# Down and output projections half by half of the columns, with each first half normalized beside the second

**Trace summary.** How to read it: one execution, slowest core, us unless ns; L and a number is a source line. 1 busy time by engine, 2 the same in 40 slices (tenths; PEclk the granted TensorE clock), 3 DMA queues, 4 the chain that set the end, 5 groups by cost and what they waited for, 6 DMA issues and landing times. The chain is left out here.

```text
span 1487.3 us, 27099 instructions
## 1 busy us (share of the span) xinstructions
PE 1405.3 (94%) x10150; PEld 1216.6 (82%) x10150; DVE 556.1 (37%) x1102; ACT 417.2 (28%) x622; POOL 193.6 (13%) x309
## 2 busy tenths in 40 slices
PE   6999999999999999999997768999899999999995
PEld 6999999999987647777773445567699999999994
DVE  3332323322251338893112446452533333322224
ACT  4333333212241231100131001340734343322223
POOL 0000000033213102212113212102500000000011
PEclk9999999999999989999998978999999999999998
DMA  5222222233322328888365744501022222223221
GB/s 190 84 86 84 85 85 84 68 115 106 94 67 75 103 73 261 261 267 265 133 220 188 244 149 170 194 6 57 29 85 85 85 86 93 89 68 90 87 80 60
DMA packets 65352, 176.76 MB, mean 119 GB/s; under 512 B 9681, under 2 KB 13778, under 8 KB 65042
## 3 DMA queue, kind: packets, MB, share of 16 engines
q1 hardware_dynamic: 49874, 131.30, 27.1%
q0 software_dynamic: 14560, 40.96, 8.4%
q10 hardware_dynamic: 864, 3.80, 0.7%
HBM read 169.00 MB, written 7.02 MB: 118 GB/s over the span
## 5 line engine op out<-in xcount | busy, mean ns | idle before, releaser
L365 PE MATMUL ps<-x_high,w_high 128*128 128x280 f32 (+1 forms) x1408 | 413.9, 294 | 17.8 <-DVE x_low L1078 10.6
L365 PE MATMUL ps<-x_high,w_low 128*128 128x280 f32 (+1 forms) x1408 | 411.0, 292 | 0.0
L365 PE MATMUL ps<-x_low,w_high 128*128 128x280 f32 (+1 forms) x1408 | 410.9, 292 | 0.0
L1072 DVE TENSOR_TENSOR w_low<-wring,w_high 128x1024 fp32r<-128x1024 f32 (+1 forms) x136 | 163.0, 1199 | 508.5 <-ACT w_high L839 508.4
L365 PEld LDWEIGHTS ps<-x_high,w_high 128*128 128x128 f32 x1408 | 267.9, 190 | 22.8 <-issue 13.6
L365 PEld LDWEIGHTS ps<-x_low,w_high 128*128 128x128 f32 x1408 | 268.0, 190 | 0.0
L365 PEld LDWEIGHTS ps<-x_high,w_low 128*128 128x128 f32 x1408 | 267.4, 190 | 0.0
L365 PE MATMUL ps<-xbuf,wring 128*128 128x280 f32 x1056 | 262.6, 405 | 1.2 <-ACT aux L839 0.9
L839 ACT ACTIVATE w_high<-wring 128x1024 fp32r<-128x1024 f32 (+1 forms) x136 | 140.7, 1035 | 423.7 <-PE ps L365 422.7
L365 PEld LDWEIGHTS ps<-xbuf,wring 128*128 128x128 f32 x1056 | 197.5, 191 | 58.3 <-issue 9.2
L365 PE MATMUL ps<-h_high,w_low 128*128 128x280 f32 (+1 forms) x704 | 203.8, 289 | 0.0
(11 more groups left out here) (190 smaller groups left out, 1184.5 us busy)
## 6 DMA issues: line engine op xcount, KB each, us to landing
wring<-in_wg SPq DMA_DIRECT2D x44, 512.0 KB, 3.4
wring<-in_wu SPq DMA_DIRECT2D x44, 512.0 KB, 3.4
wring<-in_w_in SPq DMA_DIRECT2D x33, 512.0 KB, 4.1
wring<-in_wd SPq DMA_DIRECT2D x32, 512.0 KB, 3.5
dring<-in_k_pool POOLq DMA_DIRECT2D x64, 256.0 KB, 4.5
dring<-in_k_pool SPq DMA_DIRECT2D x64, 256.0 KB, 3.9
dring<-in_v_pool POOLq DMA_DIRECT2D x64, 256.0 KB, 4.3
dring<-in_v_pool SPq DMA_DIRECT2D x64, 256.0 KB, 3.9
```

The costliest lines, as they stand in the source:

```text
L365: return nc.tensor.matmul(out, lhs, rhs, start=start, stop=stop, **kw)
L1072: v.tensor_tensor(wl[:, to, 0:n], w4[:, s, 0:n], wh[:, to, 0:n].bitcast(F32), ALU.subtract) \
```

**Timings so far.**

| what | before |
|---|---|
| median of 3 runs | 1487.87 us (1487.46 to 1488.2) |
| the profiled execution, its span | 1489.0 us, 1487.3 us |
| PE busy, weight load busy | 1405.3 us (94%), 1216.6 us (82%) |
| VectorE, ScalarE, GpSimd busy | 556.1 us, 417.2 us, 193.6 us |
| mean granted TensorE clock | 0.972 |
| ScalarE rounds the last two blocks of x | from 13.79 us on |
| DMA from 4 to 16 us after the start | 415 to 425 GB/s |
| DMA in the second down projection (1350 to 1455 us) | 82 GB/s |
| stores of y at the end | issued over 1471.11 to 1485.53 us |

**Computes.**

```python
def _layernorm(x, g, b):
    xf = x.astype(jnp.float32)
    mu = jnp.mean(xf, axis=-1, keepdims=True)
    var = jnp.mean(jnp.square(xf - mu), axis=-1, keepdims=True)
    return ((xf - mu) * lax.rsqrt(var + LN_EPS) * g.astype(jnp.float32) + b.astype(jnp.float32)).astype(x.dtype)

def _swiglu(x, wg, wu, wd):
    return (jax.nn.silu(x @ wg) * (x @ wu)) @ wd

def _macaron_layer(x, mixer, f1g, f1u, f1d, ln1g, ln1b, ln2g, ln2b, f2g, f2u, f2d, ln3g, ln3b):
    x = _layernorm(ALPHA * x + 0.5 * _swiglu(x, f1g, f1u, f1d), ln1g, ln1b)
    m, st = mixer(x)
    x = _layernorm(ALPHA * x + m, ln2g, ln2b)
    x = _layernorm(ALPHA * x + 0.5 * _swiglu(x, f2g, f2u, f2d), ln3g, ln3b)
    return x, st
```

**Patch.** The down projections of both feed-forward parts go over the eight output tiles twice, once for each half of the columns, and load and split the weight chunks in each pass. The output projection also makes one half of all tiles, then the other, with its weights kept. While the second half is multiplied, the first is centred, squared, scaled and, as far as it goes, multiplied by its gain. For the first half of normalizations 0 and 2 GpSimd squares and adds up, so that TensorE makes one mean matmul for the sum and one for the squares. In normalization 1 VectorE writes `x` (`gained`) and ScalarE only `x_high`. The squares lie in `acc`, whose table GpSimd loads later; the constants are loaded after the first roundings. The first input projection tiles and the first tile of the second feed-forward part have the second half's mean and squares between their parts. Removed bodies that stand in the kernel above are left out here.

```diff
-FF_W = [FT // 2 + KT] * 3 + [FT // 2]
+FF_W = [FT // 2 + 2 * KT] * 3 + [FT // 2]
...
-        def squares(n, a, d):
-            buf, at = (dring, 0) if n == 1 else (scr, 2 * T)
-            at += (4 * a + d % 4) * HALF
-            return buf[:, at:at + HW[n > 0]]
+        def squares(d, m):
+            return acc[:, (d % 4) * HALF:(d % 4) * HALF + HW[m]]
+        def summed(n, a):
+            return n != 1 and a == 0
+        def sq_at(i):
+            return sum(1 if summed(*divmod(j, 2)) else KT for j in range(i))
+        def sum_at(i):
+            return sum(KT - 1 if summed(*divmod(j, 2)) else KT - 2 for j in range(i))
...
-                for s in range(3):
-                    down_chunk(s, wds[m][0])
-                with loop(sp, KT - 1, [(f, 1) for f in free[:3]]) as i:
-                    for s in range(3):
-                        down_chunk(s, wds[m][bass.ds(i + 1, 1)].rearrange("a p n -> (a p) n"))
+                for a in range(2):
+                    with loop(sp, KT, [(f, 1) for f in free[:3]]) as i:
+                        for s in range(3):
+                            down_chunk(s, wds[m][bass.ds(i, 1)].rearrange("a p n -> (a p) n"))
...
+                if m == 0:
+                    for a in range(2):
+                        for up in range(2):
+                            if a == 0:
+                                pe.wait_ge(sem("wl_done"), wl_done.up())
+                            last = wide_split(m, 2 * up, up, xh, xl, parts=(a,), ready=None if up or a else 0)
+                            if a:
+                                last.then_inc(sem(f"w_free{up}"), 1)
+                else:
+                    pe.wait_ge(sem("wl_done"), wl_done.up())
+                    wide_split(m, 0, 0, xh, xl, parts=(0,), ready=KT)
+                    norm_mean(1, 1)
+                    norm_var(1, 1)
+                    pe.wait_ge(sem("wl_done"), wl_done.up())
+                    wide_split(m, 2, 1, xh, xl, parts=(0,))
+                    for k in range(KT):
+                        pe.wait_ge(sem("xl_done"), 2 * KT + k + 1)
+                        for up in range(2):
+                            for j, (w_, x_) in enumerate(((wh, xh), (wh, xl), (wl, xh))):
+                                last = mm(ps[:, 4 * up + 1, 0:HW[m]], w_[:, up, k * P:(k + 1) * P], x_[:, k, cols(1, m)],
+                                          k + j == 0, k == KT - 1 and j == 2)
+                            if k == KT - 1:
+                                last.then_inc(sem(f"w_free{up}"), 1)
                 tile(1)
                 with loop(pe, FT // 2 - 1, [(wl_done, 4), (hdone, 2)]):
                     for j in range(2):
                         tile(j)
                 pe.wait_ge(sem("h_done"), 1 + FT * (m + 1))
                 pe.wait_ge(sem("hl_done"), FT * m + 16)
-                rdone.n = 2 * (KT + 1) * m
+                rdone.n = 4 * KT * m
+                def down(a, j):
+                    pe.wait_ge(sem("r_done"), rdone.up())
+                    for s in range(3):
+                        if s == 2:
+                            pe.wait_ge(sem("hl_done"), FT * (m + 1))
+                        pe.wait_ge(sem("wl_done"), wl_done.up())
+                        wide_split(m, j, (j + s) % 2, hh, hl, 8 * s, DOWN[s] // P, FT, parts=(a,)).then_inc(sem(f"w_free{s}"), 1)
                 with loop(pe, KT // 2, [(wl_done, 6), (rdone, 2)]):
                     for j in range(2):
...
+                        down(0, j)
+                down(1, 0)
+                norm_mean(2 * m, 0)
+                down(1, 1)
+                down(1, 0)
+                down(1, 1)
+                norm_var(2 * m, 0)
+                with loop(pe, KT // 4, [(wl_done, 6), (rdone, 2)]):
+                    for j in range(2):
+                        down(1, j)
+            def norm_mean(n, a):
+                m = int(n > 0)
                 if n == 0:
                     pe.wait_ge(sem("cst_in"), 16)
-                pe.wait_ge(sem("sum_done"), (KT - 2) * (n + 1))
+                pe.wait_ge(sem("sum_done"), sum_at(2 * n + a + 1))
+                last = mm(ps[:, 4 + a, 0:HW[m]], c("mean"), rsum_t[:, cols(a, m)], True, summed(n, a))
+                if not summed(n, a):
+                    pe.wait_ge(sem("r_done"), 2 + KT * (2 * n + a + 1))
+                    last = mm(ps[:, 4 + a, 0:HW[m]], c("mean"), rs[n][:, KT - 1, cols(a, m)], False, True)
+                last.then_inc(sem("mean_full"), 1)
+            def norm_var(n, a):
                 m = int(n > 0)
...
+                if summed(n, a):
+                    pe.wait_ge(sem("sq_done"), sq_at(2 * n) + 1)
+                    mm(ps[:, 6 + a, 0:HW[m]], c("mean"), squares(3, m)).then_inc(sem("sq_free"), 1)
+                    return
+                for d in range(KT):
+                    pe.wait_ge(sem("sq_done"), sq_at(2 * n + a) + d + 1)
+                    mm(ps[:, 6 + a, 0:HW[m]], c("mean"), squares(d, m), d == 0, d == KT - 1).then_inc(sem("sq_free"), 1)
...
+                    elif t == 0:
+                        norm_mean(0, 1)
+                    elif t == 1:
+                        norm_var(0, 1)
...
-            for d in range(KT):
-                pe.wait_ge(sem("r_done"), KT + 1 + d + 1)
-                for a in range(2):
+            for a in range(2):
+                for d in range(KT):
+                    pe.wait_ge(sem("r_done"), KT * (2 + a) + d + 1)
                     for k in range(4):
                         last = mm(ps[:, 2 * (d % 2) + a, 0:HW[1]], out_weight(d)[:, k * P:(k + 1) * P], mix[:, k, cols(a, 1)],
                                   k == 0, k == 3)
-                last.then_inc(sem(f"w_free{d}" if d < 4 else "wo_done"), 1)
-            norm(1)
+                    last.then_inc(sem(f"w_free{d}" if a and d < 4 else "wo_done"), 1)
+                    if a:
+                        if d == 0:
+                            norm_mean(1, 0)
+                        elif d == 3:
+                            norm_var(1, 0)
             ffn(1)
+            for part in (norm_mean, norm_var):
+                part(2, 1)
...
-            act.dma_start(cst[:, :], consts).then_inc(sem("cst_in"), 16)
-            act.dma_start(acc[:, :], acc_tab).then_inc(sem("acc_in"), 16)
...
-                def output(j, more=True):
+                def output(a, j, more=True):
                     for s in range(3):
                         w = frees[s]
                         act.wait_ge(w.sem, w.up())
                         if more or s == 0:
                             nxt = (s + 2) % 3
                             weight_high(nxt, (j + s) % 2, DOWN[nxt])
-                    if more:
-                        ev(halves(s_buf[:, j, live(m)]), pair(j, m), scale=0.5).then_inc(sem("y_done"), 1)
-                    else:
-                        for a in range(2):
-                            ev(s_buf[:, j, cols(a, m)], ps[:, 2 * j + a, 0:HW[m]], scale=0.5).then_inc(sem("y_done"), 1)
+                    ev(s_buf[:, j, cols(a, m)], ps[:, 2 * j + a, 0:HW[m]], scale=0.5).then_inc(sem("y_done"), 1)
                 hdone = Tally(sem("h_done"), 2 + FT * m)
                 with loop(act, FT // 2 - 1, [(w, 1) for w in frees] + [(w, 16) for w in w_in_t] + [(hdone, 2)]) as i:
...
                     hidden(i * 2 + 1, 1)
                 hidden(FT - 2, 0)
                 hidden(FT - 1, 1, True)
...
+                with loop(act, KT // 2, [(w, 2) for w in frees[:3]] + [(w, 32) for w in w_in_t[:3]]):
+                    output(0, 0)
+                    output(0, 1)
+                for d in range(KT):
+                    output(1, d % 2, d < KT - 1)
+                    if d == 3:
+                        norm_std(2 * m, 0)
+                    if d in (5, 6):
+                        norm_out(2 * m, 0, range(4 * (d - 5), 4 * (d - 4)))
+            def norm_squares(n, a):
                 r, m = rs[n], int(n > 0)
+                for d in range(KT):
+                    act.wait_ge(sem("c_done"), KT * (2 * n + a) + d + 1)
+                    act.wait_ge(sem("sq_free"), sq_at(2 * n + a) + d + 1)
+                    ev(squares(d, m), r[:, d, cols(a, m)], ACT.Square).then_inc(sem("sq_done"), 1)
+            def norm_std(n, a):
+                m = int(n > 0)
                 if n == 0:
                     act.wait_ge(sem("cst_in"), 16)
...
+                act.wait_ge(sem("sq_free"), 4 + sq_at(2 * n + a + 1))
+                ev(rstd[:, cols(a, m)], ps[:, 6 + a, 0:HW[m]], ACT.Sqrt, bias=c("eps")).then_inc(sem("std_done"), 1)
+            def norm_out(n, a, ds=range(KT)):
+                r, m = rs[n], int(n > 0)
+                for d in ds:
+                    act.wait_ge(sem("n_done"), KT * (2 * n + a) + d + 1)
+                    gain = dict(scale=lng[:, 2 * n, d:d + 1], bias=lng[:, 2 * n + 1, d:d + 1])
+                    if n == 1:
```

(156 more changed lines are left out.)

22 lines of the change are left out of this document (2 added, 20 removed).

**Forecast.** It took TensorE in the projections and chains of small operations in the three normalizations as bounds: 1487.9 + 29 (refills) + 2 (VectorE delays) - 19.5 (gains) = 1499.4 us; predicted 1499 us, range 1485 to 1509, slower 0.83.

**After the run.** Run time went up by 2.7%.

| | before | after |
|---|---|---|
| median of 4 runs beside each other | 1487.66 us | 1526.12 us (1525.4 to 1530.83) |
| ratio, 95% interval | 1 | 1.0272 [1.0255, 1.0289] |
| profiled execution, its span | 1489.0, 1487.3 us | 1526.55, 1524.7 us |
| PE busy | 1405.3 us | 1409.2 us |
| mean granted TensorE clock | 0.972 | 0.968 |

What follows compares the result with a forecast made beforehand.

Steps and rivals of the forecast that it cites:

- GpSimd as the producer of the first half's mean: Down projections: the prediction has no term for GpSimd; it counts only VectorE's normalization work, some 2 us.
- normalization 1: Second normalization: one half's chain hides beside the output projection, the second half's waits mid-tile; 5 us gained.
- the refill: Down projections: a 6.2 us slot refill has only 5.25 us; 0.85 to 0.95 us per half tile, 29 us lost.
- Work of the normalization between the splits: Down projections: the first half's subtractions, reciprocal and products on VectorE delay the splits; some 2 us lost.
- Normalization 0 and the tail: After the first down projection about 5.5 us of work remains, 6 us gained; third normalization's single chain and store, 6 to 7.
- Constants out of the start: Kernel start: moving the constants out of the crowded start gains 1 to 2 us.
- The other side: Down projections: refills overlap better, a half tile loses 0.3 us, 10 us in all; about 1479 us; faster 0.1.

**Why the prediction was wrong.**

It said slower, which was right, and 1499 us, which was 27 us short: of the loss of 38 us it had 11.5. The step that failed is a term that it put at nothing, GpSimd as the producer of the first half's mean (15.3 us). Beside it stand normalization 1, forecast as a gain of 5 us and measured as a loss of 3.6, and the refill, 5.4 us short.

**The main cause of the measured outcome.** Running the down projections half by half makes each loaded chunk of 1024 columns serve 3.0 us of matmuls instead of 6, while its load (3.5 us from issue to landing), rounding (1.06) and low part (1.23) stay. The refill no longer fits behind TensorE. With only this put into the kernel before, the time went from 1488.02 to 1516.41 us, and the two down projections grew by 17.1 and 17.3 us. In the changed kernel they grew by 32.9 and 19.0 us together with what follows; everything else gave back 14.5 us.

**Refill of a slot: mechanism right, size short.** The forecast was 0.85 to 0.95 us per half tile, 29 us in all; measured alone it was 1.07 us, 34.4 us in all. It followed one path: TensorE frees the ring slot, load, rounding, low part, 6.2 us. That is the path that binds in the changed kernel: where ScalarE rounds the first chunk of a tile, at 1379.92 us for one, it waits for the load, and the `w_high` slot has been free for 0.6 us:

```profile
1379.92 1.06 ACT L887 ACTIVATE w_high<-wring 128x1024 fp32r<-128x1024 f32 x1 [2.78 <-DMA wring<-in_wd]
```

So the term was right in kind, and what makes the missing 0.12 to 0.22 us per half tile wasn't taken apart; beside GpSimd's page loads, in the first down projection, the loads took 3.7 us and not 3.5.

With the loads issued as soon as VectorE had split the slot's last chunk, the second down projection lost 10.8 of its 19.0 us and no more, and half tiles stayed at 8.7 us. Then a second path binds: `w_high` has two slots, and a 1024 chunk whose slot comes free as the 768 chunk begins has 2.25 us for about 2.7 us of rounding, low part and handovers. Chunks of 1024, 896 and 896 on top brought half tiles to 8.35 us in the first pass. This path was to be had from the trace before: low parts of 1.23 us behind roundings of 1.06 are 2.3 us without any handover, against a chunk of 2.25. The longer wait for the load hid it.

The Trainium skill, "DMA: Bandwidth & Descriptors", section "Rules for kernel authors", says to issue a transfer early and wait for it late, so that its fixed setup cost overlaps. The traces agree that an early issue hides a load: released by the split instead of by the matmuls, the same loads took 10.8 us less of the second down projection. How much of their 3.5 us is a fixed cost no run here shows.

**A first half's mean that waits for GpSimd: left out of the sum.** The prediction had the first half's normalization cost 2 us of VectorE's time and asked nothing of GpSimd. GpSimd issues indexer page loads until 379.6 us, one every 1.3 us; before the change its sums were first needed at 425 us, now at 375. TensorE waited 11.0 us in its own order of work, and then ran five us at 1.2 GHz (granted clock 0.51). With half of those page loads moved behind the sums the first down projection was 15.3 us shorter, and the median 10 us. The trace before had it (the last page load, then the first sum):

```profile
379.82 0.52 POOL L265 DMA_DIRECT2D lg<-in_i_pool  x1 [0.76 <-issue]
380.44 1.41 POOL L1467 TENSOR_TENSOR scr<-rbuf 128x560 f32<-128x560 f32 x1
```

The first sum started at 380.4 us, right behind the last page load, though the tiles came from 308.7 us on, one every 17 us.

The Trainium skill, "TensorE: Matmul & The Clock Gate", section "What's actually happening", says that an idle array falls to 1.2 GHz and comes back once it is busy. The trace agrees: 19 matmul records in the five microseconds behind the wait at a granted clock of 0.51, 49 in the six behind them at 1.00.

**Work of the normalization between the splits: right.** Forecast 2 us; with the page loads moved, the down projections took 153.4 and 150.8 us, and with nothing but the halves put into the kernel before, 152.9 and 149.2, so 0.5 and 1.6 us.

**Normalization 0 and the tail: right.** Forecast gains of 6, and of 6 to 7 us; measured 7.0 us (30.9 to 23.9) and 7.8 us (27.5 to 19.7). They came out the same within 0.1 us in every kernel that had the overlap.

**Normalization 1: wrong in sign.** Forecast 5 us gained; the stretch from attention's end to the second down projection became 3.6 us longer. In pieces, by how far the changed kernel is behind: 22.3 us when the output projection starts (1008.3 against 1030.6 us), 28.7 at its end, 22 at the end of the first feed-forward tile, 27 at the end of the second, 26 at the end of the stage. So up to the first tile's end the overlap comes out level, and the second tile loses 5 us. TensorE after the change, in the timeline (its own waits and its norm matmuls):

```profile
1062.26 2.10 PE L373 MATMUL ps<-rbuf,dring 128*128 128x272 f32 x8 [1.13 <-DVE big L1515]
1073.22 0.60 PE L373 MATMUL ps<-x_high,w_high 128*128 128x272 f32 x1 [0.53 <-POOL x_low L1582]
1074.79 1.11 PE L373 MATMUL ps<-scr,cst 128*128 128x272 f32 x2
1075.69 1.11 PE L373 MATMUL ps<-big,cst 128*128 128x272 f32 x2
...
1087.02 0.44 PE L373 MATMUL ps<-x_high,w_high 128*128 128x272 f32 x1 [2.27 <-POOL x_low L1582]
1098.65 0.56 PE L373 MATMUL ps<-x_high,w_high 128*128 128x272 f32 x1 [3.49 <-DVE w_low L1134]
```

The mean of the second half (1074.79) comes after a tile that is paced by `x_low`, although its inputs were there 4 us earlier. With it put ahead of that tile the stretch fell by 3.3 us, to 0.8 above that of the kernel before. The last row is another loss, and the larger one: the first tile now frees both of its weight slots together at its end, and the next tile waits 3.5 us for a table load of 1.28 us, a rounding and a low part; before, one slot was free earlier and the wait was 0.9. Behind the wait TensorE ran 5.5 us at 1.2 GHz (granted clock 0.50 from 1098.6 to 1104 us; before, 1.00 behind the wait of 0.9), and the second tile took 18.3 us against 13.2. That one is read from the trace and wasn't tried.

**Constants out of the start: nothing that can be told from noise.** Forecast 1 to 2 us; gate and up of the first part ended at 288.5 us after the change, 289.3 before, and between 288.7 and 290.3 us in the other kernels.

**The sum as a whole.** Between the forecast and the profiled spans lie 26 us: 15.3 of GpSimd, 5.4 of the refill and 7.5 of gains that fell short (normalization 1 by 8.6), less 2.5 in the projections and attention that nothing explains. The forecast's terms for the gains add up to 18 to 20 us, of which 19.5 is near the upper end.

**The other side.** The prediction saw a time of 1479 us if a half tile lost only 0.3 us (that sum leaves out its own 2 us for VectorE). With early loads and later page loads together a half tile lost 0.45 us, and the time was still 1492.3 us: the change needed those two and chunks of 1024, 896 and 896 to come out level (ratio 0.9996 [0.998, 1.0013]).

**What stays open.** With chunks of 1024, 896 and 896, some 3 of the 4.3 us that the second down projection's second pass still loses lie where VectorE subtracts and multiplies for the first half; no run moved that work. Whether a mean ahead of the paced tile, with even chunks, beats the kernel before wasn't run. And the stage of the projections and attention differs by up to 5.5 us between kernels that don't touch it.

**What to carry to other kernels.**

Before cutting a pass into halves, write down for each ring (loaded slots, rounded slots) how long TensorE works between the moment a slot comes free and the moment it is needed, and set the whole refill against it for every chunk, the shortest above all; halving the matmuls per chunk halves that time and leaves the refill as it is. When a step is moved earlier in TensorE's order, look up when each of its producers is free, not only how long it takes: an engine that was off the path may be busy with issuing loads just then. And release a load by the last reader of its slot, here the split, not by the consumer of the copy.

**What I had not expected of the hardware.**

GpSimd needs 1.3 us for each 32 KB page load that it issues with an address from a register: 0.52 us for the issue itself and mostly 0.76 to 1.04 us ahead of it. The wait behind it cost more than its length: 11.0 us of standing, and 15.3 us of stage time with the stretch at 1.2 GHz and all. The clock fell behind a shorter wait too: 3.5 us of standing until 1098.65 us, then 5.5 us at 1.2 GHz.
